# The norm's weights moved to second place on SyncE's queue, six more dummy matmuls tied to arrivals, and weights units taken ahead of the second x tile of each pair

### What does this kernel compute?

```python
def rms_norm(x, g):
    y = x * rsqrt(mean(x * x, axis=-1, keepdims=True) + 1e-6)
    return y * g

# layer 0, the first of two
xn = rms_norm(h, pre_norm_g[0])                 # h is x, (1, 1024, 1024)
z = einsum('bsd,de->bse', xn, a_w_in[0])        # (1024 x 1024) @ (1024 x 5120)
q_pre, f_pre, i_in, g_main, mq, g_mem = split_cols(z, A_IN_SPLITS)
o_main = hgrn2_mixer(q_pre, f_pre, i_in, ...) * silu(g_main)
o_mem = memory_attention(mq, mem_n, ...) * silu(g_mem)
h = h + rms_norm(concat([o_main, o_mem]) @ a_w_out[0], post_norm_g[0])
# layer 1: sliding-window attention in place of hgrn2_mixer, same frame
```

### What was edited?

It does four things. The load of `pre_col` goes from ScalarE's queue to second place on SyncE's. After the 14 dummies TensorE waits for that load and runs 2 more dummies, then waits for the first rounded half tile of x and runs 4 more, then goes on as before. In the queue each weights unit 1 to 3 is loaded ahead of the second x tile of its pair. ScalarE and VectorE take the units in that order too.

```diff
+WARM_PRE = 2
+WARM_X = 4
...
+            def warm(n):
+                for _ in range(n):
+                    mm(Z[:, 0, 0:P], ones[:, :], ones[:, :], start=True, stop=True)
+
             pe.wait_ge(s_set, 1)
-            for _ in range(WARM):
-                mm(Z[:, 0, 0:P], ones[:, :], ones[:, :], start=True, stop=True)
+            warm(WARM)
+            pe.wait_ge(s_pre, 16)
+            warm(WARM_PRE)
+            pe.wait_ge(s_xhi_half, 1)
+            warm(WARM_X)
...
             sp.dma_start(x_raw[:, 0, 0:HALF], t["x0"][0, 0, :, 0, :]).then_inc(s_x_first, 16)
+            sp.dma_start(pre_col[:, :, :], t["pre"]).then_inc(s_pre, 16)
             sp.dma_start(w_raw[0][:, 0, :], t[src][i][:, 0, :]).then_inc(s_w_first, 16)
...
             for p in range(1, 4):
                 load_x(2 * p)
+                load(p)
                 load_x(2 * p + 1)
-                load(p)
...
-            act.dma_start(pre_col[:, :, :], t["pre"]).then_inc(s_pre, 16)
...
             for p in range(1, 4):
                 x_high(2 * p)
+                w_high(p, p + 1)
                 x_high(2 * p + 1)
-                w_high(p, p + 1)
                 x_square(p - 1)
...
             x_low(2)
+            w_low(1, 2)
             x_low(3)
-            w_low(1, 2)
             x_low(4)
+            w_low(2, 3)
             x_low(5)
-            w_low(2, 3)
             square_sum(1, 0, 0)
             x_low(6)
+            w_low(3, 4)
             x_low(7)
-            w_low(3, 4)
```

### Where does the old version spend its time?

The page is one execution under the profiler, slowest core; times in us unless marked ns, Lnnn a source line. Parts: engine busy times, 40 slices in busy tenths (PEclk is TensorE's granted clock), DMA queues, the critical chain, the costliest instruction groups (busy, mean ns, idle before and its releaser), DMA issues.

```text
span 486.3 us, 6654 instructions; the slowest of 8 cores (482.5 to 486.3 us)
## 1 busy us (share of the span) xinstructions
PE 474.9 (98%) x2476; PEld 400.8 (82%) x2476; DVE 337.4 (69%) x556; ACT 301.6 (62%) x485; POOL 56.3 (12%) x39
## 2 busy tenths in 40 slices
PE   6999999999999999999999999999999899999995
PEld 6887899888898888888898888888877687788884
DVE  2597899738645665678345465678657997787895
ACT  3795878634363545653537684877439967658763
POOL 0000000063920000097700000000000000000000
PEclk9999999999999999999999999999999999999999
DMA  6971255000310005000346553735529778546591
GB/s 184 287 232 45 88 172 175 2 1 0 129 45 1 0 1 173 1 0 1 104 180 206 186 191 132 259 129 185 178 84 318 220 235 293 181 152 192 164 301 55
DMA packets 21362, 66.64 MB, mean 137 GB/s; under 512 B 4051, under 2 KB 4435, under 8 KB 20947
## 3 DMA queue, kind: packets, MB, share of 16 engines
q1 hardware_dynamic: 21187, 66.22, 42.1%
q10 hardware_dynamic: 144, 0.01, 0.0%
HBM read 65.69 MB, written 0.52 MB: 136 GB/s over the span
## 4 chain that ended last, share of the span: by engine, by line
PE 90%; DMA 4%; DVE 3%; ACT 2%; issue 1%; DVEq 0%; SPq 0%; ACTq 0%
PE Z L441 16%; PE Z L443 15%; PE Z L442 15%; PE S L419 4%; PE Z L464 3%; PE Z L463 3%; PE Z L462 3%; PE S L598 3%; PE S L610 2%; DMA w_raw<-in_mem_kv 2%; DMA w_raw<-in_a_in 2%; PE Z L564 2%; PE Z L563 2%; PE Z L565 2%; PE S L754 1%; PE S L770 1%
## 5 line engine op out<-in xcount | busy, mean ns | idle before, releaser
L1364 DVE TENSOR_TENSOR w_lo<-w_raw,w_hi 128x1024 fp32r<-128x1024 f32 x107 | 128.0, 1229 | 37.3 <-ACT w_hi L891 37.1
L891 ACT ACTIVATE w_hi<-w_raw 128x1024 fp32r<-128x1024 f32 x107 | 109.0, 1055 | 22.3 <-DMA w_raw<-in_mem_kv 8.6
L441 PE MATMUL Z<-w_hi,XS 128*128 128x512 f32 x192 | 78.0, 406 | 0.0
L443 PE MATMUL Z<-w_hi,XS 128*128 128x512 f32 x192 | 75.0, 391 | 0.0
L442 PE MATMUL Z<-w_lo,XS 128*128 128x512 f32 x192 | 74.9, 390 | 0.0
L1987 POOL TENSOR_TENSOR E<-E,T 128x512 f32<-128x512 f32 x14 | 23.9, 1710 | 181.5 <-ACT E L1011 181.0
L443 PEld LDWEIGHTS Z<-w_hi,XS 128*128 128x128 f32 x192 | 36.0, 188 | 7.7
L442 PEld LDWEIGHTS Z<-w_lo,XS 128*128 128x128 f32 x192 | 36.2, 189 | 6.3
L441 PEld LDWEIGHTS Z<-w_hi,XS 128*128 128x128 f32 x192 | 36.2, 188 | 6.3
L441 PE MATMUL Z<-w_hi,MHI 128*128 128x512 f32 x64 | 27.9, 437 | 0.7 <-DVE w_lo L1364 0.7
L1493 DVE TENSOR_TENSOR E<-CW 128x512 f32<-128x512 f32 x28 | 26.9, 1000 | 0.0
(11 more groups left out here) (306 smaller groups left out, 1070.7 us busy)
## 6 DMA issues: line engine op xcount, KB each, us to landing
w_raw<-in_a_in SPq DMA_DIRECT2D x39, 512.0 KB, 3.4
w_raw<-in_b_in SPq DMA_DIRECT2D x24, 512.0 KB, 4.7
w_raw<-in_mem_kv SPq DMA_DIRECT2D x16, 512.0 KB, 4.2
w_raw<-in_a_out SPq DMA_DIRECT2D x12, 512.0 KB, 3.3
w_raw<-in_b_out SPq DMA_DIRECT2D x12, 512.0 KB, 5.3
x_raw<-in_x SPq DMA_DIRECT2D x7, 512.0 KB, 15.0
w_raw<-in_kv SPq DMA_DIRECT2D x4, 512.0 KB, 6.3
MT<-in_memt SPq DMA_DIRECT2D x1, 1024.0 KB, 4.9
```

What stands on the lines that cost most here:

```text
L441: mm(bank(j), hi(k), wh, start=(n == 0), stop=False)
L443: ins = mm(bank(j), lo(k), wh, start=False, stop=end)
L891: A(w_hi[slot(u)][:, :, :], w_raw[slot(u)][:, :, :], ACT.Copy).then_inc(s_w_hi, 1)
L1364: TT(w_lo[slot(u)][:, :, :], w_raw[slot(u)][:, :, :], w_hi[slot(u)][:, :, :].bitcast(F32), ALU.subtract)\
```

### What were the times without the change?

| what | us |
|---|---|
| time, median of three runs (lowest to highest) | 489.83 (489.36 to 491.16) |
| the profiled execution's own time | 488.15 |
| its span, core 2, the slowest | 486.3 |
| spans of cores 0 to 7 | 483.8, 485.0, 486.3, 483.5, 486.1, 482.5, 483.4, 485.8 |
| TensorE busy, core 2 | 474.9 (98%) |
| ScalarE, VectorE busy, core 2 | 301.6, 337.4 |
| one issue of a DMA by SyncE, early in the span | 0.42 |
| first x half rounded by ScalarE: start, length (core 2) | 7.59, 0.72; waited 5.12 for `pre_col` |

### What did the forecast say?

The prediction took TensorE, 98% busy, to bound the whole kernel. The slowest core's 486.3 us less 0.5, with core 7 then slowest, gave a metric of 489.4; it predicted 489.3 us, range 487.8 to 491.0.

### Faster or slower?

The edit hardly moved the run time (-0.42%).

| | before | changed |
|---|---|---|
| time in us, median of 22 runs each | 489.97 | 487.83 |
| ratio, with its 95% interval | | 0.9958 (0.9947 to 0.9968) |
| the profiled execution's own time | 488.15 | 487.81 |
| its slowest core's span | 486.3 (core 2) | 486.0 (core 2) |
| mean of its eight spans | 484.6 | 484.8 |

The change is faster by 0.42%, and its interval stays clear of 1. The two profiled executions alone don't show the gain: their slowest cores differ by 0.3 us, and their average cores go the other way. Three of the 22 changed executions, like some of nearly every kernel here, ran with a lowered clock on half the chip (520 us and more); medians of times count them, while ratios and averages of spans leave them out.

The account below looks back on a forecast made before the run.

Parts of the forecast that it names:

- A clock fall costs core 2 about 2.0 us, and the dummies prevent it: First stage, tile 0 on core 2: its 24 matmuls took 7.2 us instead of 5.2 after TensorE idled 2.77 us.
- The forecast of 1.2: Start of tile 1 on core 2: 15.8 us instead of 16.98, a gain of about 1.2 us, core 4 as much.
- A dummy takes 0.43 us and the new ones fill the gap: Before the first matmul on core 2: 5.96 / 14 us per dummy; the new ones fill most of 2.77 us idle.
- lose up to 1.5 us by six serial dummies: First stage on cores 5 and 6: a loss of up to 1.5 us, with 3 us to spare.
- Core 7, at 485.8 us and without a fall, caps the gain at 0.5 us: Whole kernel: core 7 becomes the slowest at about 485.8 us or slightly less, so 486.3 falls by only 0.5 us.
- A microsecond gained in the first stage should last to the end: Whole kernel: with TensorE 98% busy, an early gain lasts, only on its core; cores 2 and 4 reach 485.1 and 484.9.
- The way to a slower time, the norm's weights landing later behind 256 KB of x: SyncE's queue: late weights and serial dummies delay every core's start by 2 us, giving 491.6; slower by over 0.5% 0.05.
- The order hides 0.5 us on core 7: First stage, core 7: tile 0 ends 0.5 us later, hidden as tile 2 waited for unit 1, which now comes earlier.

### Why was the prediction right in its direction and bounds, and short in its size?

**Main cause of the measured gain.** In the kernel before, TensorE idles up to 2.8 us between its 14 warming dummies and the first real matmul, while the first data lands. On some cores the granted clock then falls from 2.4 to 1.2 GHz for 3 to 7 us of the first stage. The six new dummies take these falls away. In the profiled executions of kernels without them the clock fell early on 9 of 32 cores, and with them on 0 of 32. All nine falls came with an idle stretch of 1.74 us or more; 12 of the 32 cores without the new dummies idled that long, and 2 of the 32 with them. One fall costs about 1.7 us: on core 2 tile 0 took 7.2 us with it, and its 24 matmuls at the 0.227 us of the full clock would take 5.4.

In 32 timed executions of the kernel before, cores whose mean clock was below 0.9955 of full speed had a span of 486.6 us on average and the others 483.8. That is more than a fall costs, as on the cores that fell the first data had come late as well (in the profiled execution their first real matmul started at 8.6 to 9.8 us, on the others at 5.9 to 7.8). Nearly every execution had such a core (31 of 32), and such a core set the time in 88% of them. There were 1.9 to 3.1 such cores per execution in the kernels without the new dummies and 0.1 to 0.6 in those with them. (This count by the mean clock includes cores whose clock fell late, between 350 and 385 us: of 13 such cores in four profiled executions without the new dummies 9 had fallen early and 4 only late.) With the whole change the average core is no faster (485.0 against 485.1 us), while the slowest of the eight is 1.7 us shorter (488.2 to 486.6). The gain is a narrower spread: cores that had kept their clock in the kernel before took 483.9 us on average, and with the change they take 485.0 (mean clock of 0.9955 or more, same chip).

With the dummies alone the kernel took 0.9983 of before (0.9957 to 1.0008), with everything but the dummies 0.9990 (0.9976 to 1.0003), and with all of it 0.9958 and 0.9969 on two occasions. The interval with everything but the dummies lies above that of the first measurement of the whole (0.9947 to 0.9968) and just overlaps that of the second (0.9956 to 0.9982), so the dummies have a part in the gain. They don't have all of it: without them, and with the falls still there, the slowest span was 486.7 us instead of 487.5, as short as with the dummies alone (486.6). That leaves a part for the earlier arrival of the norm's weights and the order of the units together, though by its ratio alone this part isn't clear of noise. How much each is worth isn't resolved, because their intervals overlap.

The Trainium skill, "TensorE: Matmul & The Clock Gate", Part 1, says that "the default state is throttled, and activity releases the throttle". The traces agree: on core 2 of the changed kernel the first dummies cost 0.43 us each, those from about 5 us on 0.22.

**"A clock fall costs core 2 about 2.0 us, and the dummies prevent it": right in kind, a little high in size.** The clock over 9.0 to 13.5 us went from 0.62 to 1.00, and tile 1 started 1.6 us earlier (16.98 to 15.40), where 1.2 was forecast. The 2.0 us took a matmul at full clock for 0.217 us, out of a row that counts cut matmuls too. In the timeline 12 of them take 2.72 us (16.98 to 19.70), 0.227 each, which makes the fall 1.7 us; with the change tile 0 took 1.6 us less. The forecast of 1.2 had taken off a later first matmul and a later unit, and neither came.

**"A dummy takes 0.43 us and the new ones fill the gap": wrong for the new ones.** 0.43 us is the price at half pace, at which most of the first 14 run. The new ones run at the full pace, 0.22 us each and 1.3 us for six. On core 2 they don't fill the gap: 2.06 us stay idle. That the clock held there anyway can't be laid to a filled gap. The dummies ended at 7.72 us there instead of 7.02. The waits for the arrivals had no part in that, as both had come before the 14 dummies were done. Over the 24 cores of three profiled executions with the dummies and the norm's weights on SyncE's queue those waits held the dummies back on one, by 0.2 us. With the dummies alone and the norm's weights late (7.17 us on its core 2) they split the idle stretch in two, into 0.52 and 0.75 us. Six more dummies without any wait were not tried. Of the two cores that were to lose up to 1.5 us by six serial dummies (5 and 6), core 5 started tile 1 earlier (13.82 to 13.43) and core 6 later (13.30 to 14.93), with their data arriving at other times than before.

**"Core 7, at 485.8 us and without a fall, caps the gain at 0.5 us": this step failed, and it is why the size was short.** It took one profiled execution's ranking of cores for that of every execution. That execution took 488.15 us, less than any of the 22 timed ones (488.75 at the least), and which core is late changes from one to the next. In the timed executions the slowest core is at 487.5 to 488.2 us on average, 2.8 to 3.1 us above the average core, and in over four fifths of them it has a low mean clock. With the change it was 1.1 to 1.5 us above. The forecast gain was 0.5 us and the measured one 2.1. That the range of 487.8 to 491.0 still held the 487.83, by 0.03 us, is luck. For core 7 itself the forecast was good: tile 1 started at 15.00 us (14.8 forecast; the 14.28 it was set against was already the end of a wait of 0.73 us, not the end of tile 0), the delay was gone by the sums over the squares (42.33 us, 42.45 before), and its span was 485.3 us.

**"A microsecond gained in the first stage should last to the end": only partly.** On core 4, 2.4 us gained by 42 us left 1.1 us at the end. Its span of 485.0 us is what was forecast (484.9) only because two misses cancel: it gained twice the 1.2 us, and half of that was lost. On core 2, 1.4 us gained by then left 0.3: it was to end at 485.1 us, ended at 486.0 and stayed the slowest. On core 4 the wait for a weights unit loaded at about 362 us grew from 0.9 to 2.0 us, with the load behind it taking 6.20 us instead of 5.07. The cores whose chain of waits holds such a load started it within 2.1 us of each other (360.3 to 362.3 us, eight cores) instead of 3.7 us (360.4 to 364.1, six cores), which would fit cores that exchange no data but load at the same time from one memory. It would also fit that cores which had kept their clock got longer (483.9 to 485.0 us). This was read from traces and times and not tested.

**The way to a slower time, the norm's weights landing later behind 256 KB of x: it went the other way.** On ScalarE's queue they let the first activation start at 3.6 to 7.8 us, above 6.0 on 10 of 24 cores. In second place on SyncE's queue it started at 3.6 to 5.8 us on 40 cores. The price is that the first half of the weights was rounded from 7.65 us on instead of 7.11, on average over the same cores, about one issue of 0.42 us. The Trainium skill, "DMA: Bandwidth & Descriptors", section "Issuing engines are not separate DMA queues", says that loads from several engines run on the same 16 DMA engines and that spreading them saves only sequencer time. The traces agree with such a price. They show something beside it: the latest start of the first activation went from 7.8 to 5.8 us.

**"The order hides 0.5 us on core 7": true where a core is early, nothing else.** The order alone made no difference (1.0002, 0.9984 to 1.0019). Together with the dummies it removes waits of up to 1.4 us on some cores, worth 0.4 us in the medians, which the intervals don't resolve.

### What carries over to other kernels?

Where the time is that of the slowest of eight cores, read the spans and clocks of many executions before saying which core caps a gain; a change can leave the average core alone and still gain by taking away a loss that only some cores have. A warming loop should last until shortly before the first real data is there; a few dummies more, once the clock is up, cost 0.22 us each here. A gain early in the kernel can shrink at a later stage that waits for loads: here 2.4 us became 1.1 on one core, and 1.4 became 0.3 on another.

### What did the runs show of the hardware?

- How long TensorE idles doesn't decide alone whether its clock falls. After 1.79 us (core 1 before) and 1.97 us (core 5 without the dummies) it fell, and after 2.06 us (core 2 of the changed kernel) it didn't. Even without the new dummies two cores kept their clock in the first stage after 2.63 us (the norm's weights moved alone, core 5) and 2.86 us (everything but the dummies, core 6). On core 5 it fell only after real matmuls had resumed: the pair at 9.77 us took 0.63, the one at 11.02 us 1.05.
- In the first 5 us the granted clock stands at 1.00 in the rows while the dummies run at half of their later pace (0.43 against 0.22 us each). The pace is the better witness there.
- One 8 KB load, issued at 0.74 us in the profile of before, let the activation behind it start anywhere between 3.6 and 7.8 us, depending on the core and the execution.
